# Load order and slots of a streamed decoder layer: slab pairs ahead of the modulation blocks that they followed

### Which function is being tuned?

```python
mod = silu(c) @ w_mod + b_mod                         # w_mod: 2048 x 12288
sh_a, sc_a, g_a, sh_f, sc_f, g_f = split(mod, 6)
hmix = rms_norm(x, gain) * (1 + sc_a) + sh_a
proj = hmix @ w_in                                    # w_in: 2048 x 4672
u, gla_q, gla_k, gla_v, gla_g, gla_low, nsa_q, kc, vc, ksl, vsl, kwn, vwn, nsa_g = split(proj)
pool_out = pool_mixer(u, w_pool, scale)               # trailing windows 2, 4, 8, 16
o_gla = gla_chunked(gla_q, gla_k, gla_v, log_a)       # gated linear attention, 4 heads
k_cmp = rms_norm(silu(blocks(kc) @ w1[0]) @ w2[0]); v_cmp = silu(blocks(vc) @ w1[1]) @ w2[1]
nsa_out = g0 * attn(q, k_cmp, v_cmp) + g1 * attn(q, selected k, v) + g2 * attn(q, window k, v)
x = x + g_a * (concat(pool_out, gla_out, nsa_out) @ w_out)
hf = rms_norm(x) * (1 + sc_f) + sh_f
x = x + g_f * ((silu(gate) * up) @ w_ffn_out)         # gate, up = split(hf @ w_ffn_in), 5632 each
```

### Which lines change?

The load order, the slots and some small buffers change. A slab pair (`k0`, `c`, `k1`) is loaded ahead of the three modulation blocks that it followed. The first 31 modulation blocks go round four slots (s0 to s3), the later ones round three (s0 to s2). The four `w1` blocks get slots by a table of their own, s3, s3, s5, s4, and s3 joins the slots of the later stream. To make room for a full slot s0, `poolw`, `hid`, `kcn` and `kcT` move to places that other buffers use at other times, `poolw` is loaded later with a semaphore of its own, and TensorE waits for it. TensorE turns the first modulation vector (`turn_back(0, 6, 0)`) one slab earlier, and waits for the second vector to be added before it computes the compressed keys. What is computed stays the same.

```diff
--- before.py
+++ after.py
@@ -80,9 +80,9 @@
 
 SLOTS = ["s0", "s1", "s2", "s3", "s4", "s5", "s6", "s7", "s8", "h0", "h1", "h2", "ow", "kt", "x1", "x2", "x3"]
 PAIR_LOADS = ([("kqv", n) for n in range(8)] + [("narrow", 0)] + [("k0", n) for n in range(4)]
-              + [("c", n) for n in range(4)] + [("k1", 0), ("k1", 1), ("w1", 0), ("k1", 2), ("w1", 1), ("k1", 3),
-                                                ("w1", 2), ("w1", 3)])
-EARLY = ["s5", "s4", "s8", "s6", "s7", "h0", "h1", "h2"]
+              + [("c", n) for n in range(4)] + [("k1", n) for n in range(4)])
+W1_SLOTS = ("s3", "s3", "s5", "s4")
+EARLY = ["s3", "s8", "s6", "s7", "s5", "h0", "h1", "h2", "s4"]
 LATE = ["ow"] + EARLY[:4] + ["kt", "x1", "x2", "x3"] + EARLY[4:]
 
 
@@ -92,7 +92,9 @@
     if kind == "front":
         return f"s{n % 4}"
     if kind == "back":
-        return f"s{1 + n % 3}"
+        return f"s{n % 4}" if n < BACK_WIDE else f"s{n % 3}"
+    if kind == "w1":
+        return W1_SLOTS[n]
     if unit in PAIR_AT:
         return f"s{4 + PAIR_AT[unit] % 2}"
     at = OWN_AT[unit]
@@ -113,10 +115,11 @@
         return [next(back) for _ in range(n)]
 
     rest = [u for u in PAIR_LOADS if u[0] != "kqv"]
-    for n, unit in enumerate(rest):
-        order.append(unit)
-        if unit[0] != "w1":
-            order += some(3 if n else 1)
+    order += rest[:2] + some(1)
+    for unit in rest[2:11]:
+        order += [unit] + some(3)
+    order += [("k1", 2)] + some(3) + [("w1", 0), ("k1", 3)] + some(2) + [("w1", 1)] + some(2)
+    order += [("w1", 2)] + some(2) + [("w1", 3)]
     own = OWN_ORDER[:FFN_AT]
     for n, unit in enumerate(own):
         order.append(unit)
@@ -130,6 +133,7 @@
     return order
 
 
+BACK_WIDE = 31
 BACK_BESIDE = (2, 5, 8, 11, 13, 15, 17, 19, 21, 23, 25)
 BACK_FFN = tuple(GU_END[g] - 1 - n for g in range(1, 9) for n in (6, 2))
 LOADS = load_order()
@@ -212,7 +216,7 @@
 
         tab, vec = at("tab", [P, C_END]), at("vec", [P, V_END])
         modc, acol, csil = at("modc", [P, 6 * KD]), at("acol", [P, KD]), at("csil", [P, KD])
-        upw, poolw, w2s = at("upw", [P, 2 * P]), at("poolw", [P, 4 * P]), at("w2s", [P, 2, 2, DH])
+        upw, w2s = at("upw", [P, 2 * P]), at("w2s", [P, 2, 2, DH])
         gd, den, coef = (at(n, [P, PAIRS, 3]) for n in ("gd", "den", "coef"))
         ss, rk, rq = at("ss", [P, 4]), at("rk", [P, 2, T * G]), at("rq", [P, H // 2])
         mneg, mc = at("mneg", [P, H]), at("mc", [P, PAIRS])
@@ -223,10 +227,9 @@
         acc_base = place[0]
         acc = at("acc", [P, D])
         cst, mrow = at("cst", [P, KD, 32], F32, acc_base), at("mrow", [P, U], F32, acc_base + 2 * KB)
-        og, hid = at("og", [P, U]), at("hid", [P, 2, P])
-        kcn, kcT = at("kcn", [P, 2, DH]), at("kcT", [P, P])
-        slot = {"s0": at("slot_s0", [P, B], F32, acc_base + 4 * KB), "ow": at("slot_ow", [P, B], F32, own_base)}
-        for name in ("s1", "s2", "s3", "s4", "s5"):
+        og = at("og", [P, U])
+        slot = {"ow": at("slot_ow", [P, B], F32, own_base)}
+        for name in ("s0", "s1", "s2", "s3", "s4", "s5"):
             slot[name] = at("slot_" + name, [P, B])
 
         split_base = place[0]
@@ -249,6 +252,8 @@
         qT, bd = at("qT", [P, H, OWN], F32, hm_base + 24 * KB), at("bd", [P, 2, 4 * DH], F32, hm_base + 28 * KB)
         mixT, o2 = at("mixT", [P, KD, OWN], F32, hm_base + 30 * KB), at("o2", [P, PAIRS, P], F32, hm_base + 34 * KB)
         oacc = at("oacc", [P, 2, DH], F32, hm_base + 38 * KB)
+        kcn, kcT = at("kcn", [P, 2, DH], F32, hm_base + 38 * KB + 512), at("kcT", [P, P], F32, hm_base + 39 * KB)
+        poolw = at("poolw", [P, 4 * P], F32, hm_base + 32 * KB)
         for i in range(3):
             slot[f"h{i}"] = at(f"slot_h{i}", [P, B], F32, hm_base + (40 + 8 * i) * KB)
         slot["kt"] = at("slot_kt", [P, B], F32, hm_base)
@@ -268,7 +273,7 @@
         bO = at("bO", [P, 2, OWN], F32, xb + 40 * KB)
         gsq, nsq0 = at("gsq", [P, U], F32, xb + 16 * KB), at("nsq0", [P, T, G * DH], F32, xb + 12 * KB)
         xs, gt = at("xs", [P, 2, G, 544], F32, xb), at("gt", [P, 8, P], F32, xb + 18 * KB)
-        hrep = at("hrep", [P, 2, 2, P], F32, xb + 22 * KB)
+        hid, hrep = at("hid", [P, 2, P], F32, xb + 17 * KB), at("hrep", [P, 2, 2, P], F32, xb + 22 * KB)
         kv_tok = [at(f"kv_tok{b}", [P, T, U], F32, xb + (24 + 8 * b) * KB) for b in range(2)]
         biasT, sbuf = at("biasT", [P, 2, S], F32, xb), at("sbuf", [P, 3, S], F32, xb + 4 * KB)
         pbuf, pT = at("pbuf", [P, 2, S], F32, xb + 10 * KB), at("pT", [P, 2, S], F32, xb + 14 * KB)
@@ -292,8 +297,8 @@
 
         landed = {name: sem("landed_" + name) for name in SLOTS}
         x_landed = [sem(f"x_landed{i}") for i in range(4)]
-        vec_landed, tab_landed, small_landed, own_landed, stored = sems(
-            "vec_landed tab_landed small_landed own_landed stored")
+        vec_landed, tab_landed, small_landed, pool_landed, own_landed, stored = sems(
+            "vec_landed tab_landed small_landed pool_landed own_landed stored")
         slab_hi, slab_low, slab_used, unit_used = sems("slab_hi slab_low slab_used unit_used")
         front_used, mrow_saved, front_turned, front_added = sems("front_used mrow_saved front_turned front_added")
         back_steps, back_turned, back_added = sems("back_steps back_turned back_added")
@@ -384,9 +389,12 @@
             for unit in LOADS:
                 load(unit)
                 if unit == ("kqv", 6):
-                    for dst, src in ((upw[0:16, :], up), (poolw[:, :], pool_w),
+                    for dst, src in ((upw[0:16, :], up),
                                      (w2s[:, :, :, :].rearrange("p a b c -> p (a b c)"), w2)):
                         sp.dma_start(dst, src).then_inc(small_landed, 16)
+                if unit == ("q", 3):
+                    sp.wait_ge(slab_used, SPLITS)
+                    sp.dma_start(poolw[:, :], pool_w).then_inc(pool_landed, 16)
                 if unit == ("out", 8):
                     sp.wait_ge(*after("qT_psum", 2))
                     sp.dma_start(x1T[:, :, :].rearrange("p a b -> p (a b)"), x_own).then_inc(own_landed, 16)
@@ -511,7 +519,7 @@
                     mm(ps[:, 4, f * OWN:(f + 1) * OWN], qhl_g[:, f * P:(f + 1) * P], fold, start=True, stop=True)
                 pe.wait_ge(*after("lgd_saved", 1))
                 transpose(ps[:, 4, P:P + 64], lgd[0:64, :], ident[0:64, 0:64]).then_inc(*stage("q_folded"))
-                pe.wait_ge(small_landed, 16 * 3)
+                pe.wait_ge(small_landed, 16 * 2)
                 tile_free("narrow", 0)
                 for f in range(2):
                     ins = mm(ps[:, 5 + f, :], upw[0:16, f * P:(f + 1) * P], lgT[0:16, :], start=True, stop=True)
@@ -571,6 +579,7 @@
 
             def compressed_keys():
                 pe.wait_ge(c_hsaved, 1)
+                pe.wait_ge(back_added, 2)
                 for m in range(2):
                     ins = mm(ps[:, 3, 0:DH], hid[:, m, :], w2s[:, 0, m, :], start=m == 0, stop=m == 1)
                 ins.then_inc(c_out, 1)
@@ -608,6 +617,7 @@
                 ins.then_inc(*stage("pool_d"))
 
             def pool_mix():
+                pe.wait_ge(pool_landed, 16)
                 pe.wait_ge(*after("pool_ds", 1))
                 for g in range(4):
                     ins = mm(ps[:, 2, 256 + g * OWN:256 + (g + 1) * OWN], poolw[:, g * P:(g + 1) * P], poolD[:, g, :],
@@ -774,7 +784,6 @@
                     past_state()
                 elif s == CB + 2:
                     linear_attention()
-                elif s == CB + 3:
                     turn_back(0, 6, 0)
                 elif s == K1 + 2:
                     compress(0, 0)
```

### What did one profiled run look like?

One profiled execution on the slowest core, in us unless ns is written; L12 is line 12 of the kernel. 1 busy time (PEld: TensorE's weight loads), 2 busy tenths in 40 slices (PEclk: granted clock), 3 DMA queues, 4 the chain that ended last, 5 costly groups with the idle time before them and its releaser, 6 DMA issues.

```text
span 1107.1 us, 8157 instructions; the slowest of 8 cores (1070.1 to 1107.1 us)
## 1 busy us (share of the span) xinstructions
PE 790.5 (71%) x3350; PEld 418.5 (38%) x3350; DVE 323.3 (29%) x469; ACT 158.6 (14%) x282; POOL 3.8 (0%) x9
## 2 busy tenths in 40 slices
PE   1789999925787635775689998866656656766766
PEld 0356566815675424662245453211111111111311
DVE  3333133455415554342136522111111111101001
ACT  4122123311110200111123311000000000000000
POOL 0000000000000000000000000000000000000000
PEclk9798888766797876888998978989888989889999
DMA  9999965545435545548997999999999999999997
GB/s 291 331 330 309 309 217 192 187 127 178 155 111 158 184 152 195 188 186 284 346 356 237 333 344 338 328 345 345 324 343 346 324 345 344 337 338 341 342 335 271
DMA packets 42693, 305.73 MB, mean 276 GB/s; under 512 B 4752, under 2 KB 4896, under 8 KB 5792
## 3 DMA queue, kind: packets, MB, share of 16 engines
q1 hardware_dynamic: 42656, 305.21, 81.4%
HBM read 304.66 MB, written 0.52 MB: 276 GB/s over the span
## 4 chain that ended last, share of the span: by engine, by line
DMA 53%; PE 29%; DVE 11%; ACT 4%; issue 2%; SPq 1%; DVEq 0%; ACTq 0%
DMA slot_s<-in_stream 32%; PE ps L428 9%; DMA slot_ow<-in_stream 9%; PE ps L434 8%; DMA slot_x<-in_stream 6%; DMA slot_h<-in_stream 6%; DVE acc L1236 5%; PE ps L446 2%; PE ps L569 1%; PE ps L461 1%; PE ps L693 1%; PE ps L668 1%; PE ps L539 1%; ACT whi L958 1%; SPq L376 1%
## 5 line engine op out<-in xcount | busy, mean ns | idle before, releaser
L1236 DVE SCALAR_TENSOR_TENSOR acc<-slot_s,csil,acc 128x2048 f32<-128x2048 f32 x60 | 141.0, 2350 | 216.5 <-DMA slot_s<-in_stream 214.9
L428 PE MATMUL ps<-whi,hmH 128*128 128x512 f32 x192 | 86.9, 453 | 21.6 <-DVE wlo L1217 21.6
L434 PE MATMUL ps<-slot_s,u_own 128*64 128x512 f32 x256 | 70.4, 681 | 34.2 <-DMA slot_s<-in_stream 33.9
L1217 DVE TENSOR_TENSOR wlo<-slot_s,whi 128x1024 fp32r<-128x1024 f32 x33 | 40.4, 1224 | 147.6 <-ACT whi L958 147.5
L428 PE MATMUL ps<-whi,hmL 128*128 128x512 f32 x192 | 83.4, 434 | 0.0
L428 PE MATMUL ps<-wlo,hmH 128*128 128x512 f32 x192 | 83.2, 433 | 0.0
L434 PE MATMUL ps<-slot_x,u_own 128*64 128x512 f32 x208 | 58.2, 697 | 33.4 <-DMA slot_x<-in_stream 33.4
L428 PE MATMUL ps<-hmH,whi 128*128 128x512 f32 (+1 forms) x112 | 49.6, 443 | 20.8 <-DVE wlo L1214 13.4
L958 ACT ACTIVATE whi<-slot_s 128x1024 fp32r<-128x1024 f32 x33 | 34.3, 1051 | 200.0 <-DMA slot_s<-in_stream 193.5
L1029 ACT ACTIVATE gu_tok<-ps 128x512 f32<-128x512 f32 x11 | 6.6, 597 | 371.0 <-PE ps L434 371.0
L428 PEld LDWEIGHTS ps<-whi,hmH 128*128 128x128 f32 x192 | 41.9, 218 | 38.9 <-issue 18.5
(11 more groups left out here) (263 smaller groups left out, 845.1 us busy)
## 6 DMA issues: line engine op xcount, KB each, us to landing
slot_s<-in_stream SPq DMA_DIRECT2D x191, 1024.0 KB, 16.0
slot_h<-in_stream SPq DMA_DIRECT2D x42, 1024.0 KB, 32.3
slot_x<-in_stream SPq DMA_DIRECT2D x30, 1024.0 KB, 33.8
slot_ow<-in_stream SPq DMA_DIRECT2D x11, 1024.0 KB, 33.2
slot_kt<-in_stream SPq DMA_DIRECT2D x10, 1024.0 KB, 33.7
xT<-in_xt SPq DMA_DIRECT2D x4, 1024.0 KB, 13.8
tab<-in_tabs SPq DMA_DIRECT2D x1, 900.5 KB, 9.9
slot_s<-in_stream SPq DMA_DIRECT2D x1, 512.0 KB, 6.5
```

The lines of the kernel that those rows point to most:

```text
L428: ins = mm(acc_, lhs, rhs, start=first and n == 0, stop=last and n == 2)
L434: ins = mm(ps[a * OWN:(a + 1) * OWN, bank, :], x, w[:, a * U:(a + 1) * U], start=first, stop=last)
L1217: TT(wlo[i][:, :], raw, whi[i][:, :].bitcast(F32), ALU.subtract).then_inc(slab_low, 1)
L1236: STT(out=acc[:, :], in0=w[:, :], scalar=csil[:, k:k + 1], in1=acc[:, :], op0=ALU.mult, op1=ALU.add).then_inc(back_steps, 1)
```

### What were the times without the change?

| | |
|---|---|
| device time, median of 3 (lowest, highest) | 1126.14 us (1115.47, 1126.61) |
| profiled execution: its own time / span of its slowest core | 1108.91 us / 1107.1 us |
| PE, DVE, ACT busy | 790.5, 323.3, 158.6 us (71%, 29%, 14%) |
| DMA: bytes, mean rate | 305.73 MB, 276 GB/s |
| chain that ended last | DMA 53%, PE 29%, DVE 11%, ACT 4% |

### What did the forecast say?

The prediction took a loop of waits, including slab-pair landings, to bound the stage from 160 to 500 us. Shortening it from 340 to 275 to 280 us gains 62 us: 1126 - 62 = 1064 us, range 1030 to 1098.

### What happened to the run time?

Faster: a run takes 6.9% less time than it did.

The kernel after takes 1033.83 us (median of 4 runs, 1030.65 to 1039.83), beside 1120.81 us of the kernel before on the same chip: ratio 0.931, 95% interval 0.918 to 0.943. The medians differ by 87 us, but the ratio leaves out executions in which the cores of one die ran longer at a lower clock, and by it the change is worth 77 us (0.0693 of 1109.7 us, the mean of the executions of the kernel before that are left). That is 15 us more than the 62 us that were forecast. The time lies inside the predicted range, 4 us above its lower end.

A forecast was written before the change was run, and what follows sets the result against it.

The forecast's parts named there:

- The cause: Slab stage, 160 to 500 us: the slab pair's 10.0 us landing leaves the wait loop, at most 110 us in 11 turns.
- The fourth slot: Modulation blocks: with the new order it lets a pair be requested about three slabs early; no size of its own.
- the stage's length: Slab stage from 160 us: 275 to 280 us instead of 340, a gain of 62 us.
- The forecast time: Whole kernel: 1126 - 62 = 1064 us, with 1030 to 1098 us in 8 of 10 cases.
- VectorE's wait for the first turned vector: In the slab stage: the earlier turn removes a VectorE wait, counted inside the 62 us, without its own size.
- From the stage to the end: Behind the stage, DMA 95 to 98% busy: the stream ends earlier by nearly the same time as the 62 us.
- The rival: Slab stage: VectorE's and TensorE's ordered steps set the turn, new waits stop the queue; 1140 us; any slower result 0.02.
- 2 x 5.9 of 24.6 us of a turn: Slab stage loop: two slabs' matmuls need only about 2 x 5.9 us of a turn of about 24.6 us.

### Why was the prediction right, and where its sizes were off?

- **The cause.** The prediction said that the landing of a slab pair, issued behind three modulation blocks that wait for VectorE, stood in every turn of the loop, and would leave it. That is shown. With the new load order alone, and three modulation slots, the kernel takes 0.931 of the time of before (0.929 to 0.934), as the whole change does (0.931); with the old order and three slots but all the rest of the change it takes 0.991. The order is thus worth 6.0% (0.931 / 0.991), and it brings the last slab matmul from 465.7 to 399.7 us. ScalarE's wait for pairs falls from 181.3 to 26.5 us by it, and from 193.5 to 17.9 us by the whole change. The chain of waits of the kernel before has ten landings between 190 and 480 us, 98.7 us together; that of the kernel after has two from 160 us to its last slab, both of compression blocks. The order also moves the compression blocks in the list, and TensorE's wait for them falls from 30.1 to 16.1 us. That is the smaller part: 45 of the 66 us stand already at the low part of the first `k1` slab (353.6 and 308.6 us, median core), ahead of the first compression.
- **The fourth slot.** The prediction gave it a share in the gain. None can be seen beside the order: 0.931 with three slots, and 0.930 (0.926 to 0.934) with four and a later turn of the first modulation vector. With the old order it is worth 1.9% (0.972 against 0.991), since it then takes 1.3 us off a turn. The load list fits this: in the old order the block right ahead of a pair needs a slot that VectorE frees one slab before the pair is wanted; in the new order the block ahead of it needs a slot that is freed three slabs before, with three slots as with four.
- **The step that was mis-sized** is the stage's length, "275 to 280 us instead of 340, a gain of 62 us". No sum was given for it. Against the 236 us of TensorE work that the prediction names, it leaves 39 to 44 us of TensorE idle, where there were 104. The stretch of 340 us also held about 20 us behind the last slab of the median core. Measured up to that slab, median of the eight cores: 319 us before, 218.2 busy and 100.8 idle; 241 us after, 207.4 busy and 33.6 idle. So the stretch became 78 us shorter: 67 us of idle time, where about 62 were forecast, and 11 us of TensorE's busy time, which the prediction took as fixed. The profile after has a higher granted clock there (0.82 to 0.90, before 0.76 to 0.81), but the gain does not hang on it: with the turn of the first vector put back behind the later slab, the stretch was 73 us shorter at 0.77 to 0.81.
- **The forecast time**, 1064 us, was 30 us too high. About half is the gain, 77 us and not 62; the other half is the 1126.14 us that it was subtracted from, where the mean that the ratio uses is 1109.7 us.
- **VectorE's wait for the first turned vector** was to go with the earlier turn. It did not: VectorE waited 18.1 us for the first two turned vectors before, the longer wait 12.8 us, and 18.6 us after, the longer one 10.7 us. This step of the prediction failed, and it cost nothing: with the turn put back behind the later slab VectorE waited 25.5 us, and the ratio was 0.930, so the earlier turn brings nothing measurable in the new order.
- **From the stage to the end.** The prediction let the gain through to the end "by nearly the same time", since the stream behind is bound by DMA. Two kernels that differ by the order alone bear this out: the last slab is 66.0 us earlier (465.7 and 399.7) and the median core's span 61.6 us shorter (1078.3 and 1016.7). In the profile of the whole change 77.8 us earlier became 65.2 us shorter; there two cores went through 430 to 600 us at a granted clock of 0.73 and 0.76, the six others at 0.84 to 0.89. The three other executions of the same kernel have median spans of 1014.0 to 1020.4 us, where the profiled one has 1029.3, so most of this loss belongs to that execution.
- **The rival,** that the ordered steps and not the landing set the turn, and that new waits stop the queue near the stage's end, did not come: with the landing out of the turn the last slab came 78 us earlier, and up to 430 us the load queue waited once, 5.9 us, for a compression block to be used, and TensorE's wait for such blocks fell from 30.3 to 18.8 us.
- **What bounds the stage now** is not one engine. Without a third of TensorE's slab products (37 us of busy time) the kernel after took 0.914 of the time of before instead of 0.931, with the last slab some 20 us earlier, and the kernel before took 0.983 (0.977 to 0.989). The prediction counted the matmuls as 2 x 5.9 of 24.6 us of a turn and let the landing set the pace; the products are one term among VectorE's and ScalarE's ordered steps in both kernels, and how large a term in each is open.

The Trainium skill, Perfetto Trace Analysis, Optimization Strategy, says that the same gap repeating on the engine that should be saturated can mean that there is too little memory for the next tile. The gap here came back in every turn (26.3 us on average), and one more modulation slot, in the old order, brought 1.9% where the new order, with no slot more, brought 6.0%: here the gap came from the order of the loads, and the measurement decides. By the same section one finds what the engine waits for at a gap and makes that start sooner; this trace agrees, with 193.5 us of waits for landed pairs.

### What carries over to other kernels?

Where one queue issues all loads in a fixed order and waits for slots, a block stands behind every slot wait ahead of it in the list. For each block that an engine needs soon, look at which step the load ahead of it waits for, and put the urgent block in front of those that wait for a late step, before giving anyone more slots. Read the gain as the idle time of the busiest engine in that stretch, cut off exactly where the stretch ends, and see whether what follows is bound by the stream, for only then does it reach the end.

### What did the hardware show that was not expected?

- With a third of the slab products left out, the granted TensorE clock over the stretch from 160 us to the last slab was lower: in the kernel before 0.73 to 0.76 on the eight cores instead of 0.76 to 0.81, in the kernel after 0.74 to 0.78 instead of 0.82 to 0.90. These are means; the clock's two levels are 1.2 and 2.4 GHz. How much of the second difference comes from the products is open, as the kernel after with the late turn, with all its products, had 0.77 to 0.81. The 192 products that were left out would be about 44 us at the pace of 96 slab matmuls at 156 us of the profile after (22.15 us, in 50 us with a granted clock of 0.97), an estimate; TensorE was busy only 37 us less. Part of what leaving work out should show may be hidden by the lower clock; that was not tested.
- The same kernel's time differs by more than the smallest effects here: 19 executions of the kernel before, beside the three groups of runs, took 1094.3 to 1131.4 us. Only ratios against runs of the same group told a difference of 1% apart.
